# Key norms of a delta rule, computed in the projection stage or inside its turns

## What was changed

A key tile (16 of them: four channel blocks of tokens 0 to 1663) is squared by ScalarE as soon as its z stands in `zo`, and TensorE sums the squares of each head, for 13 turns, into one PSUM bank; a turn lies in 32 rows (`KEY_ROWS`) and 128 columns of it. Two roots copy the bank out, into a part of the buffer `u`; the state space stage clamps and inverts them into `home.norms`. In `delta_rule` the five steps of `KEY_NORM` run for turns 13 to 15 and the sample alone; `ss` and `kinv` work on whole columns in place of two halves. All four cyclic orders are replaced.

```diff
@@ -113,6 +113,8 @@
 NMASK = 6
 FULL_AT = NMASK * C
 MASKS_W = FULL_AT + (2 + HP) * P
+KEY_ROWS = 2 * GC
+NKEYS = LAST_AT // TB
 RW_COLS = ("w0", "a0", "k_k", "k_a", "r_k", "lnx_g", "lnx_b")
...
@@ -182,6 +186,24 @@
         self.kah, self.ka1, self.w0h, self.a0h = [self.derived[:, i] for i in range(4)]
         self.col = {n: self.cols[:, i] for i, n in enumerate(RW_COLS)}
         self.par_in, self.z_in = e.sem("par_in"), e.sem("z_in")
+        self.norms_ready = e.sem("norms_ready")
+
+    def norm_of(self, s, width):
+
+        at_ = s % 4 * KEY_ROWS
+        return self.norms[at_:at_ + KEY_ROWS, s // 4 * TB:s // 4 * TB + width]
+
+
+def whole_keys(u):
+
+    flat = u[:].rearrange("p k t -> p (k t)")
+    pick = flat[:, 0:HP * KEY_ROWS].rearrange("p (j c) -> p j c", c=KEY_ROWS)
+    return pick, flat[:, 2 * NOUT * L:2 * NOUT * L + 4 * TB]
+
+
+def key_blocks(x):
+
+    return [x[0:P, 0:NKEYS // 4 * TB], x[0:NKEYS % 4 * KEY_ROWS, NKEYS // 4 * TB:(NKEYS // 4 + 1) * TB]]
 class Drive:
...
@@ -448,6 +470,9 @@
         sq_ready, ssum_ready, ms_ready = e.sem("sq_ready"), e.sem("ssum_ready"), e.sem("ms_ready")
         rms_ready, inv_ready = e.sem("rms_ready"), e.sem("inv_ready")
         tile_mm, out_ready = e.sem("tile_mm"), e.sem("out_ready")
+        key_out, key_mm = e.sem("key_out"), e.sem("key_mm")
+        pick, key_norms = whole_keys(u)
+        kk = poles.before_CA[:, KD * TW:(KD + 3) * TW].rearrange("p (i t) -> p i t", t=TW)
         PASSES = [((0, 1), [*range(KU), *range(KU + KR, KIN - 1)]), ((2, 3), [*range(KU), *range(KU + KR, KIN - 1)]), ((4,), [*range(KIN)])]
...
@@ -458,6 +483,8 @@
         TILES = [BY_BLOCK[i] for i in (0, 2, 1, 3)] + BY_BLOCK[4:]
         PLACE = [BY_BLOCK.index(t) for t in TILES]
         PASS_OF = [p for p, (xs_, _) in enumerate(PASSES) for _ in xs_]
+
+        KEYS = [i for i, t in enumerate(TILES) if KU + KR <= t[2] < KU + 2 * KR and t[3] < NT - 1]
         def last_use(x):
...
@@ -740,6 +769,23 @@
                     wait_place_free(act, i)
                     W = LASTP if last else TW
                     act.activation(zo[:, place(i), 0:W], zrow[q % 2][:, 1:1 + W], ACT.Copy, scale=rest[:, z:z + 1]).then_inc(own_ready, 1)
+
+                def squared_keys(i):
+
+                    if i not in KEYS:
+                        return
+                    n, j = KEYS.index(i), TILES[i][2] - KU - KR
+                    act.wait_ge(poles.par_in, 16 * poles.LOADS)
+                    act.wait_ge(z_ready, z_count(i) + 1)
+                    if n >= 3:
+                        act.wait_ge(key_mm, n - 2)
+                    act.activation(kk[:, n % 3], zo[:, place(i), :], ACT.Square, scale=home.col["k_k"][:, j:j + 1]).then_inc(key_out, 1)
+
+                def key_roots():
+
+                    act.wait_ge(key_mm, len(KEYS))
+                    for to, x in zip(key_blocks(key_norms), key_blocks(fills[0])):
+                        act.activation(to, x, ACT.Sqrt).then_inc(key_out, 1)
                 def fill_out(n):
...
@@ -804,7 +850,10 @@
                         fill_out(n)
                     for _ in PASSES[p][0]:
                         own_share(i)
+                        squared_keys(i - 2)
                         i += 1
+                    if b == PASS3 - 2:
+                        key_roots()
             @block.vector
             def _(dve):
...
@@ -963,8 +1012,25 @@
                         pe.wait_ge(rms_ready, x)
                     pe.matmul(pn[:, 0:cols(x)], ones[:], ssum[:, 0:cols(x)], start=True, stop=True).then_inc(ms_ready, 1)
+                def key_sums(i):
+
+                    if i not in KEYS:
+                        return
+                    n, (_, _, m, x) = KEYS.index(i), TILES[i]
+                    pe.wait_ge(poles.par_in, 16 * poles.LOADS)
+                    pe.wait_ge(key_out, n + 1)
+                    at_ = x * TW
+                    while at_ < (x + 1) * TW:
+                        s, end = at_ // TB, min((at_ // TB + 1) * TB, (x + 1) * TW)
+                        to = fills[0][s % 4 * KEY_ROWS:(s % 4 + 1) * KEY_ROWS, at_ - s * TB + s // 4 * TB:end - s * TB + s // 4 * TB]
+                        last = pe.matmul(to, pick[:, m - KU - KR], kk[:, n % 3, at_ - x * TW:end - x * TW], start=(n == 0 and s < 4), stop=(n == len(KEYS) - 1))
+                        at_ = end
+                    last.then_inc(key_mm, 1)
+
                 def fill(n):
+                    if n == 0:
+                        pe.wait_ge(key_out, len(KEYS) + 2)
                     if n >= 2:
                         pe.wait_ge(drive.fill_out, n - 1)
                     kind, a, b, c = FILLS[n]
...
@@ -1019,6 +1085,7 @@
                             mm.then_inc(tile_mm, 1)
                         if k in FILLS_AT.get(b, {}):
                             fill(FILLS_AT[b][k])
+                    key_sums(i - 4)
                     if i in (3, 4):
                         mean_square(i - 3)
                     if x == PASSES[p][0][-1] and b - 1 in NORM_AT:
...
@@ -1441,21 +1508,22 @@
 HALF = [slice(0, HD), slice(HD, P)]
-PE_TURN = ("AqbT.b-|D2.b-|S.b-- ss X4.a-|Vt.b- AqkT.b-|D4.b- squares-- AqbT.a-|Z32.a- RHv.a- kinv X32.a-|RH.a- D8.b-|AqkT.a- bonus Z64.a- spread-- "
-           "X64t.a- X4.b-|Yv.a-|AakT.b- U.a- Z32.b-|AabT.a|Vt.a Y.a- g S.a-|X32.b-|RHv.b- D2.a w+ a+ Z64.b-|RH.b- D4.a|AakT.a X64t.b- Yv.b-|AabT.b U.b- "
-           "D8.a|Y.b- centred- ")
-DVE_TURN = ("y_bonus- y_gate- bonus+ Dt.a+ D.a+ O.a+ Sadd.a X32.b S.a Dt2.a+ Xt32.b hat_b.b+ AakT.a+ X64t.b X2.a+ Dt4.a+ Dt.b+ D.b+ O.b+ ld++ L++ X3.a+ "
-           "sg++ Dt8.a+ AqbT.b+ Dt2.b+ Sadd.b AqkT.b+ X4.a+ nmax++ inv++ S.b Xt.a+ X2.b+ Dt4.b+ AqbT.a+ kkn++ X32.a+ y_inv b++ Xt32.a+ Dt8.b+ X3.b+ "
-           "hat_b.a++ AqkT.a+ X64t.a+ X4.b+ y_scale AakT.b+ Xt.b+ ")
-ACT_TURN = ("Y.b- D8.a y_centre- Bt.b D2.b nrm+ D4.b decays Vt.b Z32.a y_root- e2+ e3+ RH.a D8.b Z64.a th++ U.a Kt.b Z32.b kk2++ Y.a bb g+ Vt.a+ Bt.a+ "
-           "D2.a+ Z64.b RH.b sx++ D4.a+ wt++ Kt.a+ U.b at++ ")
-POOL_TURN = ("kT.b-- kp- rk- aT.a- X.a- kT.a- aT.b- rT.a- X.b- rT.b- t ")
+PE_TURN = ("squares-- ss AqbT.b- Z32.a- Vt.b- RHv.a- D8.b- spread-- X32.a-|RH.a- kinv X4.b- AqkT.b-|Z64.a- g Z32.b- AakT.b-|X64t.a- X32.b- bonus "
+           "U.a-|AabT.a Z64.b- Yv.a- S.a-|RHv.b- Y.a-|D2.a w+ a+ X64t.b-|RH.b- AqkT.a|D4.a U.b-|AabT.b|Yv.b- Y.b-|D8.a D2.b|S.b- centred- X4.a|Vt.a "
+           "AqbT.a D4.b|AakT.a ")
+DVE_TURN = ("y_gate- Xt32.b Dt.a+ D.a+ bonus+ O.a+ Sadd.a S.a Dt2.a+ sg++ X64t.b hat_b.b+ AqkT.a+ Dt4.a+ X2.a+ Dt.b+ D.b+ O.b+ X3.a+ Dt8.a+ Dt2.b+ Sadd.b "
+           "X4.a+ S.b AqbT.a+ Xt.a+ AakT.a+ X2.b+ Dt4.b+ ld++ L++ AqbT.b+ y_inv nmax++ inv++ X3.b+ Dt8.b+ y_scale X32.a+ kkn++ X4.b+ Xt32.a+ Xt.b+ b++ "
+           "y_bonus AqkT.b+ X64t.a+ hat_b.a++ AakT.b+ X32.b+ ")
+ACT_TURN = ("U.b-- wt D8.a- Y.b-- D2.b- Bt.b- y_centre-- D4.b- Vt.a- Kt.a- y_root-- nrm Z32.a- D8.b- RH.a- Vt.b- e2 e3 Z64.a- Z32.b- kk2+ th+ Kt.b- U.a- "
+           "g Z64.b- decays bb- D2.a Bt.a sx+ Y.a- at+ RH.b- D4.a ")
+POOL_TURN = ("rT.a+ aT.b+ t++ X.b+ kT.b+ rT.b+ kp++ rk++ aT.a++ X.a++ kT.a++ ")
 CROSSED = ["AabT", "AakT", "AqbT", "AqkT", "Vt", "RH", "S", "Y"]
 WIDE = ["AabT", "AakT", "D4", "D8"]
 TWO_TERMS = ["S", "Y"]
 OPENING = {"RHv": "RH", "Yv": "Y"}
-STATE_ONLY = ["AqbT", "AqkT", "Yv", "Y", "rT", "rk", "sg", "bonus", "sx", "bb", "g"]
+KEY_NORM = ["kk2", "ss", "nrm", "nmax", "inv"]
+STATE_ONLY = KEY_NORM + ["AqbT", "AqkT", "Yv", "Y", "rT", "rk", "sg", "bonus", "sx", "bb", "g"]
 FINISH = ["centred", "squares", "spread", "y_centre", "y_root", "y_inv", "y_scale", "y_bonus", "y_gate"]
 NBANK = 6
 LAST_READ = {"AabT": ("act", "Bt"), "AakT": ("act", "Kt"), "D4": ("dve", "X2"), "D8": ("dve", "X3"), "S": ("dve", "Sadd")}
...
@@ -1646,6 +1714,11 @@
                     until(signal(engine, name, q), VALUE[engine][name, t, q])
             return until, after
+
+        def sum_k(s):
+
+            at_ = s % 4 * KEY_ROWS
+            return side[1][at_:at_ + KEY_ROWS, 0:width(s)]
         def width(t):
             return TS if is_samples(t) else TB
...
@@ -1846,10 +1919,10 @@
                         dve.tensor_tensor_scan(B["L"][:, 0:HP * W], seg[:, 0:HP * W], B["ld"][:, 0:HP * W], 0.0, ALU.mult, ALU.add).then_inc(prep_dve, 1)
                     elif step == "nmax":
                         after("act", "nrm", s)
-                        dve.tensor_scalar(n8[:, 0:W], n8[:, 0:W], L2_EPS, None, ALU.max).then_inc(prep_dve, 1)
+                        dve.tensor_scalar(home.norm_of(s, W), home.norm_of(s, W), L2_EPS, None, ALU.max).then_inc(prep_dve, 1)
                     elif step == "inv":
                         after("dve", "nmax", s)
-                        dve.reciprocal(n8[:, 0:W], n8[:, 0:W]).then_inc(prep_dve, 1)
+                        dve.reciprocal(home.norm_of(s, W), home.norm_of(s, W)).then_inc(prep_dve, 1)
                     elif step == "sg":
                         after("act", "sx", s)
```

(53 more changed lines are left out.)

## The program it belongs to

```python
r, k, v = z[..., :c1], z[..., c1:c2], z[..., c2:c3]      # z: projection, token-shifted
...
kk = (k * k_k).reshape(hs)                                # (batch, seq, 8 heads, 64)
kk = kk / jnp.maximum(jnp.sqrt(jnp.sum(kk * kk, axis=-1, keepdims=True)), L2_EPS)
...
def step(S, inp):
    r_t, w_t, k_t, v_t, kk_t, a_t = inp
    sa = jnp.einsum('bhvk,bhk->bhv', S, -kk_t)
    S = (S * w_t[:, :, None, :] + sa[..., None] * (kk_t * a_t)[:, :, None, :]
         + v_t[..., None] * k_t[:, :, None, :])
    return S, jnp.einsum('bhvk,bhk->bhv', S, r_t)
```

## Where the time went without the edit

| | before |
|---|---|
| time, median of 3 runs | 1106.94 us (1104.31 to 1152.69) |
| the profiled execution: time, span of its slowest core | 1114.46 us, 1112.7 us |
| spans of the 8 cores | 1096.4 to 1112.7 us |
| busy in the span: TensorE, its weight loads | 992.8 us, 950.4 us |
| busy: VectorE, ScalarE, GpSimd | 775.3, 537.9, 376.9 us |
| chain of work that ended last: all TensorE | 23% of the span, 22% of it one line of the dense tail |

### Its profile

The page is one execution under the profiler, slowest core; times in us unless marked ns, Lnnn a source line. Parts: engine busy times, 40 slices in busy tenths (PEclk is TensorE's granted clock), DMA queues, the critical chain, the costliest instruction groups (busy, mean ns, idle before and its releaser), DMA issues. The chain is left out here.

```text
span 1112.7 us, 33787 instructions; the slowest of 8 cores (1096.4 to 1112.7 us)
## 1 busy us (share of the span) xinstructions
PE 992.8 (89%) x14354; PEld 950.4 (85%) x14354; DVE 775.3 (70%) x1544; ACT 537.9 (48%) x1122; POOL 376.9 (34%) x524
## 2 busy tenths in 40 slices
PE   5799799999999828698889888889988999999996
PEld 5799799999998727587888888889878999999995
DVE  5657884965354883587988978887755688886453
ACT  5342252224553324575767767656544444444452
POOL 0000679950395510433434434343340132330000
PEclk9899899999998969699999999988886899999998
DMA  7833564273453270113130101210007356556621
GB/s 198 233 96 80 126 189 140 64 181 116 138 119 95 74 167 17 38 44 100 35 88 25 46 26 27 69 36 20 4 12 219 106 187 185 180 174 191 189 88 40
DMA packets 124966, 115.84 MB, mean 104 GB/s; under 512 B 30464, under 2 KB 111488, under 8 KB 124800
## 3 DMA queue, kind: packets, MB, share of 16 engines
q1 hardware_dynamic: 124816, 113.68, 36.4%
HBM read 95.77 MB, written 16.71 MB: 101 GB/s over the span
## 5 line engine op out<-in xcount | busy, mean ns | idle before, releaser
L1015 PE MATMUL in_pp<-in_x_hi,in_w_hi 128*128 128x416 f32 (+1 forms) x352 | 132.7, 377 | 31.1 <-DVE in_w_lo L815 31.1
L1016 PE MATMUL in_pp<-in_x_lo,in_w_hi 128*128 128x416 f32 (+1 forms) x352 | 126.1, 358 | 0.0
L1017 PE MATMUL in_pp<-in_x_hi,in_w_lo 128*128 128x416 f32 (+1 forms) x352 | 126.0, 358 | 0.0
L2190 PE MATMUL rw_ring<-rw_XD,rw_Dpt 64*64 64x128 f32 (+1 forms) x1584 | 96.4, 261 | 15.6 <-DVE rw_Dpt L1900 15.1
L1015 PEld LDWEIGHTS in_pp<-in_x_hi,in_w_hi 128*128 128x128 f32 x352 | 69.1, 196 | 35.9 <-DVE in_w_lo L815 22.8
L742 ACT ACTIVATE home_zo<-in_zrow,in_rest 128x416 f32<-128x416 f32 (+1 forms) x50 | 31.8, 636 | 135.9 <-issue 82.5
L2190 PEld LDWEIGHTS rw_ring<-rw_XD,rw_Dpt 64*64 64x64 f32 x1584 | 77.9, 137 | 21.5 <-DVE rw_Dpt L1900 18.5
L815 DVE TENSOR_TENSOR in_w_lo<-home_raw,in_w_hi 128x1024 fp32r<-128x1024 f32 x38 | 56.5, 1487 | 53.6 <-ACT in_w_hi L709 53.2
L1376 PE MATMUL tail_bank<-tail_xn_hi,tail_w_hi 128*128 128x264 f32 (+1 forms) x272 | 79.5, 292 | 0.0
L1376 PE MATMUL tail_bank<-tail_xn_lo,tail_w_hi 128*128 128x264 f32 (+1 forms) x272 | 78.2, 287 | 0.0
L1376 PE MATMUL tail_bank<-tail_xn_hi,tail_w_lo 128*128 128x264 f32 (+1 forms) x272 | 78.1, 287 | 0.0
(11 more groups left out here) (443 smaller groups left out, 3291.3 us busy)
## 6 DMA issues: line engine op xcount, KB each, us to landing
home_raw<-in_w_in SPq DMA_DIRECT2D x38, 512.0 KB, 4.6
early_raw<-in_w_gate SPq DMA_DIRECT2D x15, 512.0 KB, 4.2
early_raw<-in_w_val SPq DMA_DIRECT2D x15, 512.0 KB, 3.7
scratch_zr<-home_zo SPq DMA_DIRECT2D x36, 208.0 KB, 2.4
home_raw<-in_w_down SPq DMA_DIRECT2D x8, 512.0 KB, 3.6
early_raw<-in_w_down SPq DMA_DIRECT2D x8, 512.0 KB, 3.8
home_raw<-scratch_zr SPq DMA_DIRECT2D x7, 576.0 KB, 5.2
home_raw<-in_w_gate SPq DMA_DIRECT2D x7, 512.0 KB, 4.3
```

What stands on the lines that cost most here:

```text
L1015: pe.matmul(out, wh[:, k, :], of_slot(xh, x, k), start=(k == 0), stop=False)
L1016: pe.matmul(out, wh[:, k, :], of_slot(xl, x, k), start=False, stop=False)
L1017: mm = pe.matmul(out, wl[:, k, :], of_slot(xh, x, k), start=False, stop=(k == KD - 1))
L2190: last = pe.matmul(out[HALF[1 - i] if crossed else h, j, :], l[h, j], by, start=alone or (opens and n == 0 and j == 0), stop=alone or (clo ...
```

## A guess before measuring

TensorE was taken to set the delta rule's pace, VectorE close behind, and to have no room in the projection. Delta rule -18, projection +14, clamp and reciprocal +1: about -3 us, so 1102 us, range 1088 to 1114.

## On the chip

Change in run time: +1.1%.

The changed kernel takes 1117.12 us (median of 4 runs, 1114.24 to 1119.84); the kernel before, timed beside it, 1105.72 us. The ratio is 1.0107 with a 95% interval of 1.006 to 1.0154: slower by about 12 us. The profiled execution took 1114.45 us with a slowest span of 1112.5 us.

What follows compares the result with a forecast made beforehand.

Steps and rivals of the forecast that it cites:

- the change adds 16 such tiles: Projection: 16 tiles of key sums, each in four pieces, cost TensorE some 14 us, none of it hidden.
- priced each at 0.87 us: Projection: price of an fp32 product of 416 columns, from three that took 2.6 us.
- 18 us predicted: Delta rule: gives back 14.6 us of TensorE and a part of 15.0 us of waits, 18 us in all.
- 14.6 us of TensorE, 1.12 a turn: Delta rule, 13 turns: the sums of squares leave TensorE, and their 14.6 us should be given back.
- a part of its waits: Delta rule: part of TensorE's 15.0 us of waits for VectorE's transposed power goes, as the engines it waits for are lighter.
- The rival: Projection costs 18 us, as key tiles stall TensorE for squares; turns give 12; 1113 us; no chance of its own.
- A worse order for the end of the stage: Delta rule, in the rival: later turns with outputs get a worse order; no separate size or chance.
- within 2%: Whole kernel: time within 2% of before, chance 0.92; faster by over 2% had 0.06, slower 0.02.
- the clamp and the reciprocals: Outside the turns: clamp and reciprocal of all norms add an estimated 1 us.
- the roots and their table loads: Delta rule turns: ScalarE loses the square root and both table loads, 2.6 us a turn.

## Review

### Why the prediction missed

**The main cause.** The kernel took 1117.12 us, 1.0107 of the time before, where 1102 (1088 to 1114) had been forecast. The change made GpSimd start CA, the table that it computes for the state space stage, 53 us later (at 249.8 in place of 196.5 us), because the squared keys were put in the buffer that CA fills. CA then ran beside VectorE's conversion of the last token tile (it makes the low parts of the tokens for the projection's third pass), just where TensorE needs the result. VectorE's operations with two SBUF inputs took 1.5 to 2.1 us in place of 0.63, and one tile of the projection's products (24 instructions) took 17.3 us in place of 6.1. From the end of the key sums to the end of that tile TensorE fell back by 12.6 us. With the squares in another buffer and that wait gone, the kernel took 1.0011 of the time before; the kernel before with only GpSimd's start put back to about the same place took 1.0126, and there that tile took 17.2 us. So the loss at this place went with the rest of the change kept, and came with nothing else of the change made.

**The failed step: "the change adds 16 such tiles ... some 14 us and nothing of it hidden. ScalarE and VectorE have room there."** The prediction put the cost of moving the sums into the projection into TensorE's products alone, priced each at 0.87 us, and found no other cost. The price was too high. It came from three products that stand alone, where six instructions of 508 ns keep TensorE busy for 2.6 us. The instructions of the key sums overlap each other far more: 128 of them, of 265 ns, took 6.7 us for all 16 tiles. The first pass's sums went into a wait that TensorE had before the second pass, and the second pass's eight sums pushed the tiles behind them back by 4.4 us. So 4.4 us arrived, not 14. What cost more was the wait of GpSimd for the last key sum, which the prediction put at nothing without a reason. It looked at whether TensorE, VectorE and ScalarE had room for more work; it did not ask what the move did to the engine whose work was displaced. VectorE had room over 100 us (62.92 busy before), and none in the ten where it mattered (10.00 from 278 to 288 us on core 4, where the kernel before had 3.37).

**The delta rule: 18 us predicted, 9.2 measured** (7.0 to 10.6, by the cores taken). The sum counted 14.6 us of TensorE, 1.12 a turn, as time given back, and a part of its waits. TensorE's busy time in a turn did not fall at all, 18.26 to 18.31 us, though the trace has 22 instructions fewer in a turn. Taking the norms out took 0.36 us a turn from it with the old orders and 0.76 with the new ones, not 1.12, and the new orders added 0.41 to 0.81. As one example, the product of RH with the transposed inverse, 416 instructions of 224 and 225 ns from 500 to 780 us of core 4, kept TensorE busy for 17.7 us before and for 24.5 after: its instructions overlap each other less. What the turns gained, 0.55 us each, is waits. Some 4 us more came ahead of the first state update (36.3 to 32.3 us from the stage's first TensorE instruction), where the chain of the norm was in the way; that it was this chain is not shown by itself. The end of the stage gave 5 us back: from the first state update of the last full turn to the dense tail it took 31.0 us in place of 26.0, with the old orders and the norms gone 25.9, with the new orders and the norms still in the turns 29.7, so most of this comes with the new orders. Work and order can't be priced apart here: with the old orders in the changed kernel the whole took 1131.72 us and the delta rule 391.3, with the new orders in the kernel before 1122.76 and 399.7, so the same removal made the delta rule 5.1 us longer with the old orders and 22.7 us shorter with the new.

**The rival.** The prediction named 1113 us by way of a dear projection (18 us) and a small gain in the turns (12). The projection did lose 18.2 and the turns gave 9.2, but the 18 came by another mechanism than the named one, in which each square stalls TensorE; TensorE waited for a square only once, 2.5 us. That the two figures lie so near is luck. A worse order for the end of the stage, which the rival names too, was there. The chance for "within 2%" held, the range and the direction did not. The 1.0011 that was measured without the late start lies in the range, but not by the forecast's terms: the projection lost 9.7 us there, not 14, and the delta rule gave 8.8, not 18.

**What was right.** The state space stage took the clamp and the reciprocals without loss (29.6 and 29.7 us), and the roots and their table loads left ScalarE (14.02 to 10.90 us a turn). TensorE's weight loads did wait less for VectorE's transposed powers, 1.5 us in 280 in place of 15.0, but only by the new orders: with the old ones and the norms gone it was 21.4.

**How the two engines met.** In the changed kernel a VectorE operation of 0.64 us that began 0.02 us behind a GpSimd one of 2.27 us took 2.71, and VectorE's operation on a TensorE product, with one input in PSUM, kept its 0.58 us beside GpSimd. The Trainium skill, SBUF — State Buffer, section "SBUF: two separate sides", says that VectorE with two SBUF inputs and GpSimd reading SBUF share a port pair, that whichever starts first holds it for its whole instruction, and that the other blocks. The trace agrees.

### What to carry to other kernels

Before work is moved, look for the buffer it borrows, and for whoever has to wait until it is given back: an engine with time to spare can still do harm by working at another time. Where the engines run in fixed orders, as here, work that is taken out can turn into waits; in this kernel the gain came only with an order made for what was left, and that order was worse than the old one (399.7 and 386.2 us) for the work as it had been.

### What the runs showed of the hardware

The collision of GpSimd with VectorE was there before the change too, and free. From 196 to 234 us of the kernel before (core 4), GpSimd's CA ran beside the same kinds of VectorE operations:

```profile
L876 DVE SCALAR_TENSOR_TENSOR home_zo<-in_zrow,in_shift_mu,home_zo 128x416 f32<-128x416 f32 x9 | 14.4, 1600 | 0.1
L815 DVE TENSOR_TENSOR in_w_lo<-home_raw,in_w_hi 128x1024 fp32r<-128x1024 f32 x4 | 10.5, 2634 | 2.4 <-ACT in_w_hi L709 2.3
L859 DVE TENSOR_TENSOR in_zrow<-in_pp,in_rstd 128x416 f32<-128x416 f32 x10 | 5.8, 580 | 0.0
```

The first two, with both inputs in SBUF, took 2.2 to 2.5 times as long as with GpSimd idle (1600 against 641 ns, 2634 against 1224), the third, with one input in PSUM, took its usual 580 ns, and TensorE was still busy for all of the 100 us from 200 to 300, as nothing that it needed was late. The stall costs more than its wait: TensorE was busy for 5.48 of the 12 us from 277 to 289, and from 289 to 295 us its granted clock was 0.50, the lower of its two levels, where the kernel before had 1.00; a product instruction of the projection took 0.54 us there in place of 0.34. And a strided place for an operand has a price: with neighbouring elements 258 apart ScalarE's square of 416 columns took 1077 ns in place of 628, and an instruction of TensorE's product of 128 such columns 419 ns in place of 284.
